# A routed encoder block: router logits taken from x2, leaner index tables, and weight loads issued in another order around the stores of h2

## What was changed

The router weights are scaled by g_ffn once (wr_scaled), the transposes read x2 (resid), and the row factor is applied when the logits are read out of PSUM. ScalarE makes the h2 rows for DRAM, without g_ffn; g_ffn is applied when gathered rows are copied after their transpose (rows_out). The choice of experts masks all 64 logits at once. Ids are 2 * token + k, so the table for gathers is the id table shifted right; the tables come from PSUM in two operations, and the weights of the combination are made after them for all tiles together. w_up of expert 2 and two more loads stand elsewhere in SyncE's order: the store of the last h2 tile now stands behind down of expert 1 and gate of expert 2 (4 MB), and up of expert 2 (2 MB) stands before the wait for the stores.

```diff
-            sp.dma_start(wr[:, :, 0:NG], w_rg.rearrange("(p c) g -> p c g", c=NC)).then_inc(wr_in, 16)
-            sp.dma_start(wr[:, :, NG:NG + NE], w_re.rearrange("(p c) g -> p c g", c=NC)).then_inc(wr_in, 16)
+            sp.dma_start(wr[:, :, :], w_r).then_inc(wr_in, 16)
+            sp.dma_start(gcols[:, :, :], g_cols).then_inc(gcols_in, 16)
...
-            sp.dma_start(gffn, g_ffn.partition_broadcast(P)).then_inc(gffn_in, 16)
             sp.wait_ge(m_lo_done, NJ)
             sp.dma_start(resid[:, :, :], x).then_inc(x_in, 16)
             load_whole(1, 1, GATE)
-            for t in range(NT):
+            def store_h2(t):
                 sp.wait_ge(h2_ready, t + 1)
                 sp.dma_start(h2_dram[t * P:(t + 1) * P, :], h2p[:, t % 2, :, :].rearrange("p c q -> p (c q)")
                              ).then_inc(h2_stored[t % 2], 16)
+            for t in range(NT - 1):
+                store_h2(t)
             sp.wait_ge(o_done, 2 * NT)
             load_down(1, 1, 0)
             load_down(1, 1, 1)
             load_whole(2, 2, GATE)
+            store_h2(NT - 1)
+            load_whole(2, 2, UP)
             for b in range(2):
                 sp.wait_ge(h2_stored[b], 16 * NT // 2)
             sp.wait_ge(logits, NT)
             load_whole(1, 1, UP)
-            load_whole(2, 2, UP)
             load_down(2, 2, 0)
...
+            def x2_transposes(t):
                 for h in range(2):
+                    pe.wait_ge(x2_ready, 2 * t + h + 1)
                     if t >= 1:
                         pe.wait_ge(h2T_ready, 2 * t - 1 + h)
                     for c in range(4):
-                        last = pe.transpose(bank[4 + h][:, c * P:(c + 1) * P], h2p[:, t % 2, 4 * h + c, :], ident[:])
+                        last = pe.transpose(bank[4 + h][:, c * P:(c + 1) * P],
+                                            resid[:, t, (4 * h + c) * P:(4 * h + c + 1) * P], ident[:])
                     last.then_inc(h2T_ps, 1)
...
-            out_proj(1)
-            h2_transposes(0)
+            out_proj(1, (0,))
+            x2_transposes(0)
+            out_proj(1, (1,))
+            router_logits(0)
             out_proj(2, (0,))
-            router_logits(0)
+            x2_transposes(1)
+            prefix(0)
             out_proj(2, (1,))
-            prefix(0)
-            h2_transposes(1)
+            router_logits(1)
             out_proj(3, (0,))
-            router_logits(1)
-            h2_transposes(2)
-            out_proj(3, (1,))
+            x2_transposes(2)
             prefix(1)
+            out_proj(3, (1,), slice(0, 2))
             router_logits(2)
-            h2_transposes(3)
+            out_proj(3, (1,), slice(2, NC))
+            x2_transposes(3)
+            prefix(2)
             router_logits(3)
-            prefix(2)
             prefix(3)
+            def tables(p):
+                pe.wait_ge(rv_ready, 2 * NT * p + 2 * NT)
+                for q in range(2 * NT):
+                    last = pe.matmul(bank[7][0:CAP, 0:NE], r_all[:, q, :], v_all[:, q, :], start=(q == 0),
+                                     stop=(q == 2 * NT - 1))
+                last.then_inc(tab_ps, 1)
+            tables(0)
...
-            def act_h2T(t):
-                for h in range(2):
+            def act_h2T(t, halves=(0, 1)):
+                for h in halves:
                     act.wait_ge(h2T_ps, 2 * t + h + 1)
                     if t >= 1 and h == 0:
                         act.wait_ge(logits, t)
                     act.activation(h2T[:, 4 * h:4 * h + 4, :].rearrange("p c q -> p (c q)"),
                                    bank[4 + h], ACT.Copy).then_inc(h2T_ready, 1)
-            def act_exps(t):
+            def act_h2(t):
+                act.wait_ge(rst_ready, t + 1)
+                if t >= 2:
+                    act.wait_ge(h2_stored[t % 2], 16 * (t // 2))
+                act.activation(h2p[:, t % 2, :, :].rearrange("p c q -> p q c"),
+                               resid[:, t, :].rearrange("p (q c) -> p q c", c=NC), ACT.Copy, scale=rst[:, t:t + 1]
+                               ).then_inc(h2_ready, 1)
+            def act_gexp(t):
                 act.wait_ge(ngm_ready, t + 1)
-                act.activation(gexp[:], lg[:, 0:NG], ACT.Exp, bias=ngm[:], accum_out=gsum_e[:]).then_inc(gexp_done, 1)
-                act.wait_ge(e2_ready, t + 1)
-                act.activation(e2[:], eif[:, 0:1], ACT.Exp).then_inc(e2_done, 1)
+                act.activation(gexp[:], lg[:, 0:NG], ACT.Exp, bias=ngm[:], accum_out=gsum_e[:, t:t + 1]
+                               ).then_inc(gexp_done, 1)
             act_square(0)
+            act_h2T(0)
+            act_h2(0)
             act_square(1)
-            act_h2T(0)
-            act_exps(0)
+            act_gexp(0)
             act_h2T(1)
+            act_h2(1)
             act_square(2)
-            act_exps(1)
+            act_gexp(1)
             act_h2T(2)
+            act_h2(2)
+            act_gexp(2)
+            act_h2T(3, (0,))
             act_square(3)
-            act_h2T(3)
-            act_exps(2)
-            act_exps(3)
+            act_h2T(3, (1,))
+            act_h2(3)
+            act_gexp(3)
+            act.wait_ge(e2_ready, NT)
+            act.activation(e2[:], e2[:], ACT.Exp).then_inc(e2_done, 1)
...
+            dve.wait_ge(wr_in, 16)
+            dve.wait_ge(gcols_in, 16)
+            dve.tensor_tensor(wr[:, :, :], wr[:, :, :], gcols[:, 0, :].unsqueeze(2).to_broadcast([P, NC, NG + NE]),
+                              ALU.mult).then_inc(wr_scaled, 1)
...
-                dve.wait_ge(gffn_in, 16)
-                dve.wait_ge(rst_ready, t + 1)
-                if t >= 2:
-                    dve.wait_ge(h2_stored[t % 2], 16 * (t // 2))
-                    dve.wait_ge(h2T_ps, 2 * (t - 1))
-                dve.scalar_tensor_tensor(h2p[:, t % 2, :, :].rearrange("p c q -> p q c"),
-                                         resid[:, t, :].rearrange("p (q c) -> p q c", c=NC), rst[:, t:t + 1],
-                                         gffn.rearrange("p (q c) -> p q c", c=NC), ALU.mult, ALU.mult
-                                         ).then_inc(h2_ready, 1)
...
             def route(t, ranks_of=None):
                 dve.wait_ge(logits, t + 1)
+                dve.wait_ge(rst_ready, t + 1)
                 if t >= 1:
-                    dve.wait_ge(e2_done, t)
-                dve.tensor_copy(lg[:], bank[6][:, 0:NG + NE]).then_inc(logits_read, 1)
+                    dve.wait_ge(gexp_done, t)
+                dve.tensor_scalar(lg[:], bank[6][:, 0:NG + NE], rst[:, t:t + 1], None, ALU.mult
+                                  ).then_inc(logits_read, 1)
                 dve.wait_ge(logits_read, t + 1)
                 link(dve.max(gmax[:], lg[:, 0:NG]))
                 dve.tensor_scalar(ngm[:], gmax[:, 0:1], -1.0, None, ALU.mult).then_inc(ngm_ready, 1)
                 link(dve.max_index(gidx[:], gmax[:], lg[:, 0:NG]))
                 link(dve.tensor_copy(gidf[:], gidx[:, 0:1]))
-                link(dve.tensor_scalar(gmask[:], iota_e[:, 0:NG], gidf[:], None, ALU.is_equal))
-                link(dve.tensor_tensor(elm[:].rearrange("p (g e) -> p g e", g=NG),
-                                       lg[:, NG:NG + NE].rearrange("p (g e) -> p g e", g=NG),
-                                       gmask[:].unsqueeze(2).to_broadcast([P, NG, NE // NG]), ALU.mult))
-                link(dve.tensor_reduce(el8[:], elm[:].rearrange("p (g e) -> p e g", g=NG), AX.X, ALU.add))
-                link(dve.max(em8[:], el8[:]))
-                link(dve.max_index(ei8[:], em8[:], el8[:]))
-                link(dve.tensor_copy(eif[:], ei8[:, 0:2]))
-                link(dve.scalar_tensor_tensor(eid[:, t, :], gidf[:].to_broadcast([P, 2]), float(NE // NG), eif[:],
-                                              ALU.mult, ALU.add))
+                link(dve.tensor_scalar(elm[:], iota_g[:], gidf[:], -BIG, ALU.not_equal, ALU.mult))
+                link(dve.tensor_tensor(elm[:], elm[:], lg[:, NG:NG + NE], ALU.add))
+                link(dve.max(em8[:], elm[:]))
+                link(dve.max_index(ei8[:], em8[:], elm[:]))
+                link(dve.tensor_copy(eid[:, t, :], ei8[:, 0:2]))
                 if ranks_of is not None:
                     rank_of(ranks_of)
-                for k in range(2):
-                    link(dve.tensor_scalar(onehot[:, k, :], iota_e[:], eid[:, t, k:k + 1], None, ALU.is_equal))
-                dve.tensor_tensor(member[:, t, :], onehot[:, 0, :], onehot[:, 1, :], ALU.add
-                                  ).then_inc(member_ready, 1)
-                dve.tensor_tensor(eif[:, 0:1], em8[:, 1:2], em8[:, 0:1], ALU.subtract).then_inc(e2_ready, 1)
+                link(dve.tensor_scalar(onehot[:, 0, :], iota_e[:], eid[:, t, 0:1], None, ALU.is_equal))
+                dve.scalar_tensor_tensor(member[:, t, :], iota_e[:], eid[:, t, 1:2], onehot[:, 0, :],
```

(147 more changed lines are left out.)

12 lines of the change are left out of this document (1 added, 11 removed).

## The computation

```python
merged = sigmoid(ga) * y_a + sigmoid(gb) * y_b
x = x + merged @ w_out                       # x2
h2 = rmsnorm(x, g_ffn)
g_logits, e_logits = h2 @ w_rg, h2 @ w_re    # 8 groups, 64 experts
g_idx = argmax(g_logits)
top_l, top_i = top_k(e_logits of group g_idx, 2)
gate = softmax(g_logits)[g_idx] * softmax(top_l)
y = silu(xe @ w_gate[e]) * (xe @ w_up[e]) @ w_down[e]   # rows xe of h2 routed to e
x = x + sum of gate * y over the two experts
return rmsnorm(x, g_final)
```

## Where the time went without the edit

| what | value |
|---|---|
| time, median of 3 | 1423.82 us |
| the profiled execution: time, span | 1421.85 us, 1420.1 us |
| TensorE busy, share of the span | 1186.0 us, 84% |
| VectorE busy | 393.9 us, 28% |
| hardware queue's share of 16 DMA engines | 80.1%, 451.23 MB |
| store of the last h2 tile issued | 384.28 us |
| its landing, after issue | 2.9 us |
| loads of w_down (1 MB) issued just behind it, median time to landing | 14.5 us |
| gathers from 340 to 470 us, issue to landing, min/median/max | 2.6/5.8/8.2 us |
| DMA share 380 to 385, 385 to 390, 390 to 410, 410 to 420 us | 0.00, 0.98, 1.00 to 1.02, 0.62 |
| TensorE's wait for the first gather | 11.2 us |
| TensorE's waits for w_up in the expert stage | 163.0 us in 89 |

### Its profile

The page is one execution under the profiler, slowest core; times in us unless marked ns, Lnnn a source line. Parts: engine busy times, 40 slices in busy tenths (PEclk is TensorE's granted clock), DMA queues, the critical chain, the costliest instruction groups (busy, mean ns, idle before and its releaser), DMA issues. The chain is left out here.

```text
span 1420.1 us, 17021 instructions
## 1 busy us (share of the span) xinstructions
PE 1186.0 (84%) x5606; PEld 608.1 (43%) x5606; DVE 393.9 (28%) x753; ACT 239.4 (17%) x368; POOL 161.1 (11%) x291
## 2 busy tenths in 40 slices
PE   7999999999949997888777878787787878888870
PEld 6888888888823332223222322232232223222220
DVE  6755555564731111111111111111111111111115
ACT  6433223332201111001100110011011001100111
POOL 1000000000011211111111111111111111111101
PEclk9999999999969999999999999999999999999995
DMA  8533333335289999999999999999999999999964
GB/s 295 217 102 91 89 92 100 89 103 193 84 347 403 408 406 412 411 403 414 408 411 411 415 412 418 413 418 416 415 408 413 411 405 413 409 417 412 416 275 178
DMA packets 75858, 459.86 MB, mean 324 GB/s; under 512 B 13248, under 2 KB 13248, under 8 KB 26560
## 3 DMA queue, kind: packets, MB, share of 16 engines
q1 hardware_dynamic: 70560, 451.23, 80.1%
q0 software_dynamic: 5280, 8.40, 1.8%
HBM read 453.63 MB, written 10.81 MB: 327 GB/s over the span
## 5 line engine op out<-in xcount | busy, mean ns | idle before, releaser
L670 PE MATMUL bank<-ring,arena 128*64 128x512 f32 x2048 | 500.4, 638 | 165.1 <-DMA ring<-in_w_up 163.0
L670 PEld LDWEIGHTS bank<-ring,arena 128*64 128x64 f32 x2048 | 152.7, 145 | 510.1 <-issue 306.7
L694 PE MATMUL y_ps<-ring,arena 128*64 128x512 f32 x1024 | 233.8, 598 | 3.2 <-ACT arena L830 1.0
L1109 DVE COPY arena<-bank 128x512 f32<-128x512 f32 x64 | 44.3, 692 | 684.6 <-PE bank L658 684.6
L520 PE MATMUL bank<-ring_r 128*128 128x512 f32 x640 | 200.0, 394 | 8.6 <-DVE ring_r L882 8.6
L830 ACT ACTIVATE arena<-bank 128x256 f32<-128x256 f32 x64 | 24.5, 383 | 650.2 <-PE bank L682 650.2
L520 PEld LDWEIGHTS bank<-ring_r 128*128 128x128 f32 x640 | 119.7, 189 | 32.7 <-issue 8.6
L520 PE MATMUL bank<-ring_r,arena_r 128*128 128x512 f32 x320 | 125.2, 391 | 0.0
L694 PEld LDWEIGHTS y_ps<-ring,arena 128*64 128x64 f32 x1024 | 69.3, 136 | 119.6 <-issue 115.1
L442 POOL DMA_INDIRECT y_rows<-arena,sca_idx x64 | 56.9, 889 | 547.1 <-issue 492.6
L1119 DVE COPY arena<-y_ps 64x512 f32<-64x512 f32 x64 | 44.3, 693 | 152.3 <-PE y_ps L694 152.3
(11 more groups left out here) (151 smaller groups left out, 633.5 us busy)
## 6 DMA issues: line engine op xcount, KB each, us to landing
ring<-in_w_gate SPq DMA_DIRECT2D x128, 1024.0 KB, 22.3
ring<-in_w_up SPq DMA_DIRECT2D x128, 1024.0 KB, 28.4
ring<-in_w_down SPq DMA_DIRECT2D x128, 1024.0 KB, 28.5
arena<-in_w_in SPq DMA_DIRECT2D x56, 512.0 KB, 3.6
ring<-y_rows SPq DMA_DIRECT2D x4, 1024.0 KB, 7.9
arena<-in_w_out SPq DMA_DIRECT2D x7, 512.0 KB, 3.3
ring<-in_xT SPq DMA_DIRECT2D x4, 512.0 KB, 6.8
resid<-in_x SPq DMA_DIRECT2D x1, 2048.0 KB, 7.8
```

The source lines that it names most:

```text
L670: last = pe.matmul(bank[b][k * CAP:(k + 1) * CAP, :], xs[b][:, c, :], ring[:, 3 * s + k, c * FE:(c + 1) * FE], start=(c == 0), stop=(c == ...
L694: last = pe.matmul(bank[4 + b][h * CAP:(h + 1) * CAP, :], hidT[:, c, :], ring[:, 3 * s + DOWN, c * D + h * HALF:c * D + (h + 1) * HALF], s ...
L1109: dve.tensor_copy(xs[b].rearrange("p c r -> p (c r)"), bank[6]).then_inc(xs_ready, 1)
```

## A guess before measuring

The prediction took DMA at 411 GB/s to bound the kernel from about 420 us; an earlier gather moves the stream by about 5 us, y_rows reads may give half a microsecond: 1418.5 us, range 1414.5 to 1423.

## Measured

Run time stayed within half a per cent, down by 0.26%.

The kernel after takes 1418.37 us (median of 9 runs, 1416.85 to 1419.45) beside 1421.81 us for the kernel before on the same chip: ratio 0.9974, 95% interval 0.9965 to 0.9983, so 2.4 to 5.0 us less. The span of the profiled execution is 1416.1 us, 4.0 us less.

The account below looks back on a forecast made before the run.

Parts of the forecast that it names:

- DMA bounds the kernel from 420 us on, so an earlier start of the stream moves the end one for one: Weight stream from about 420 us: queues full at 411 GB/s, the whole stream moving by about 5 us.
- The loads moved ahead save no bytes; what sets the end is when the first half slot is released: Filling of three weight slots before expert 0: loads moved ahead gain nothing; TensorE's first release at 419.07 us sets the end.
- The routing chain loses 2.5 us: Router, logits to tok_tab, 11.3 us: loses group mask, table arithmetic and weights, some 2.5 us.
- The last logits come at 384.5 to 386, out_proj ends 1 to 2 us later: Before routing: h2's scaling (2.0 us) and the wait behind route(2) leave the chain; last logits previously at 389.9 us.
- The store of the last h2 tile becomes the last wait, landing at 395 to 397: Before the first gather: store issued at about 386.5 us behind 4 MB, which take 10 us; tables ready at about 395.
- GpSimd needs some 2.5 us before the gather's issue, so 398.5: GpSimd between the store's landing and the first gather: some 2.5 us, gather issued at 398.5 in place of 403.54 us.
- The contiguous reads of y_rows may give half a microsecond: Reads of y_rows: being contiguous, they may save half a microsecond.
- The rival: Last h2 store waits 14.5 us, landing after 401; gather takes 8.2 in place of 5.8 us; about 1427 us; slower: chance 0.07.

## Afterwards

### Why the prediction was right or wrong

The main cause: from about 420 us the kernel is a stream of weights at 411 GB/s, and its end is set by how many bytes have been moved before. The change closes idle time of the DMA engines between 380 and 420 us, at both ends: loads begin at 382.4 in place of 384.7 us and go on through the wait for h2, and the first refill of the ring comes at 414.8 in place of 419.1 us. From 340 to 430 us 1.62 MB more were moved, worth 3.9 us; the span fell by 4.0 us, the time by 3.4 us (ratio 0.9974, 0.9965 to 0.9983). Neither part does it alone. With the new routing chain and the old order of loads the kernel took 1422.5 us: its loads began only at 390.4, as they stand behind a store that is issued later. With the new order and the old chain it took 1422.5 us: its queues ran empty at about 410 us and waited 7.5 us for the refill. The kernel before took 1421.4 us beside both.

- **"DMA bounds the kernel from 420 us on, so an earlier start of the stream moves the end one for one": right.** From the first refill to the end it is 1001.0 us before and 1001.3 us after.
- **"The loads moved ahead save no bytes; what sets the end is when the first half slot is released": this is the step that failed.** It took a DMA share of 0.62 from 410 to 420 us for a sign that the ring is full well ahead of the refill, whatever the chain does. The loads had drained only at about 416.5 us, 2.6 us ahead of the refill. A chain faster by more than that needs faster loads too. With the new chain and the old order of loads the refill came at 413.7 us, 5.4 us earlier than before, and the time did not fall, as the queues were still full (share 1.01). With only the 2 MB put behind the wait, the kernel took 1420.6 us in place of 1418.4, though the refill moved by 0.4 us. With an operation of 2.9 us put on GpSimd ahead of the first gather, the kernel after took 1420.5 us (its trace had 1.3 us of delay even before the operation, so not all of this is the operation's); with the operation, the new chain and the old order of loads it took 1422.6 us, as without the operation (1422.5), though the refill came 1.75 us later.
- **"The routing chain loses 2.5 us": right in kind, too small.** It lost 3.4 us (11.35 to 7.99).
- **"The last logits come at 384.5 to 386, out_proj ends 1 to 2 us later": wrong by 2.6 us or more.** They were read at 388.59. out_proj ended about 3 us later (SyncE's wait for it ended at 382.38; with the old program of TensorE and the new order of loads, at 379.29), as a prefix product and the logits of tile 2 (1.91 us) now stand ahead of its end. Both halves of the last x2 tile then stood behind the routing of tile 2 on VectorE: the tile was ready 1.9 us after the end of out_proj, where it had been ready after 0.7 us. So the wait behind that routing did not leave the chain, as forecast; it moved. The logits of tile 3 took 3.41 us, mostly at a granted clock of 0.50, and were read 0.87 us later than in the run with the store issued by ScalarE (387.72), where the clock was 1.00 until 391 us. That left tok_tab at 396.4 us, 4.6 and not 6 us earlier.
- **"The store of the last h2 tile becomes the last wait, landing at 395 to 397": right, partly by luck.** It landed at 397.2, behind the 4 MB, which had landed at about 396. It was issued at 389.0, later than the 386.5 forecast, as the last x2 tile was ready 4.1 us later than before (384.25 against 380.18), and took 8.2 us where 8.5 to 10.5 had been put. That the store, and not tok_tab (396.58), was the last wait shows in the run with the old order of loads: there it landed at 393.0, and gat_idx was copied 0.9 us after tok_tab. By the Trainium skill, *DMA: Bandwidth & Descriptors*, section "Issuing engines are not separate DMA queues", DMAs of all engines run on the same 16 DMA engines and interleave. The run with the store on ScalarE's queue agrees: 8.1 us against 8.2.
- **"GpSimd needs some 2.5 us before the gather's issue, so 398.5": too small.** From the landing of the store to the issue of the gather it took 3.5 us (397.2 to 400.67), against 2.3 us from tok_tab to it before. A likely reason, not tested: in the program GpSimd waits for the stores before it reads the number of passes and sets up its loop, and these steps now come after the store. A second wait for the stores stands just ahead of the gather, so the first might be left out.
- **"The contiguous reads of y_rows may give half a microsecond": nothing.** From their issue to the end 31.8 us both times.
- **The rival (slower, about 1427 us, when the store lands after 401 and the gather takes 8.2 us)** did not come: the store landed at 397.2 us and the gather's rows 6.6 us after their issue. Its two prices were misread. 14.5 us is the median of four loads of w_down, of which the two just behind the store took 6.3 and 8.3 us and two issued at about 392 us took 20.7 and 23.4. And 2.6/5.8/8.2 us mixes four stores of h2 with seven gathers: the gathers alone took 4.7/6.5/8.2 us, and the first one 6.9.

The refill came 4.2 us earlier in the traces, 3.15 us of it by the chain. The other 1.1 us is luck of the executions profiled: TensorE's first 32 products of expert 0 took 8.79 us in place of 9.87, but three other kernels with the new chain took 9.80 to 9.90, and the old chain with the new order of loads took 8.94. Luck is also how close the time came: 1418.4 us against 1418.5 forecast, as the kernel before took 1421.8 us in this comparison and not the 1423.8 from which the forecast started. The gain was 3.4 us where 5.3 had been put, and the chain reached the gather with 2.9 us in place of 5.

### What to carry to other kernels

When a ring is filled ahead of a stream that is bound by DMA, write down two moments: when the loads that fill it have drained, and when the first slot is released. In these eight traces the end moved with the later one, so shorten both, and count megabytes moved by a fixed time rather than one chain. A share of DMA over a wide window does not say when the queues ran dry; read it in slices of about a microsecond. Before a store on which the next step waits is placed behind megabytes of loads, weigh what it costs in latency (2.9 us without, 8.2 us with them here) against the idle time it fills: here the fill was worth more.

### What the runs showed of the hardware

A half-megabyte store took 2.6 to 3.0 us into idle queues and 7.9 to 10.6 us when 4 to 6 MB of loads had been issued in the 4.8 to 6.6 us before it, and its own queue did not make it land sooner. By the Trainium skill, *DMA: Bandwidth & Descriptors*, section "Queues, rings and completion order", each DMA engine takes packets in turn from the queues that have work. By that rule a store on a queue of its own should get ahead of loads queued earlier on another. The trace agrees: the store issued by ScalarE at 389.0 landed at 397.1, two loads of 1 MB issued by SyncE at about 384.4 and 385 landed at about 399 and 401. Why it landed no sooner than on SyncE's queue, where these two loads stood behind it, was not tried.

The first gather took about 7 us from its issue to TensorE's start on its rows in these orders of the loads (403.54 to 410.55 before, 400.67 to 407.40 after, 403.01 to 409.90 with the loads alone), though the fastest of the seven gathers between 400 and 470 us in the kernel before landed in 4.7 us.

TensorE's granted clock fell to 0.5, its level of 1.2 GHz, after pauses of one to three microseconds, and stayed there until TensorE had worked on expert 0 for some microseconds. The moment differs between executions: about 384 us in the kernel before, between 385.5 and 386 us in the kernel after, and shortly after 391 us in the run with the store issued by ScalarE. By the Trainium skill, *TensorE: Matmul & The Clock Gate*, section "HAM oscillation — how this bites in real kernels", a wait for data lets the clock drop, so that the next work starts at half rate; the traces agree: 32 products took 8.5 to 9.9 us after the wait for the gather, and 7.1 us once the clock was back (424.01 us in the kernel before).
